# Hybrid GLA/SSD decoder layer: stage 3 of the previous token block woven into stage 2, with sigmoid gates built from exp and ln

## The chip, the cores and the metric

The kernel runs on all 8 cores of one Trainium2 chip. Each core takes one prompt sequence of 2048 tokens and 16 of the 128 sample tokens; the cores exchange nothing. The metric is the device time of the slowest core, in microseconds (us). PE is the matmul engine, PEld its weight load, DVE the vector engine, ACT the activation engine, POOL the general engine, SP the engine that issues most transfers. Every engine works through its own list of instructions in order; semaphores make one wait for another.

## What is computed

One layer runs a gated linear attention branch (GLA) and a Mamba-2 branch (SSD) side by side on the same normalised input, merges them by sigmoid gates and projects the sum.

```python
hn = rmsnorm(x, norm_g)
proj = hn @ w_in
q, k, v, g, a_lr, z, xbc, dt_raw, gate_a, gate_b = split(proj)
o, S_new = gla_recurrence(q, k, v, log_a, S0)        # then rmsnorm, times silu(g)
xbc_c = silu(causal_conv(xbc)); y, h_new = ssd_recurrence(...)   # then times silu(z), rmsnorm
merged = sigmoid(gate_a) * (o @ w_br_gla) + sigmoid(gate_b) * (y @ w_br_ssd)
out = x + merged @ w_out                             # then a final rmsnorm
```

## The kernel before

The prompt is cut into 8 blocks of 256 tokens (`NSC`, `SC`); each block has two halves of 128 tokens for the recurrences. A block goes through four generators; each `yield` in one of them ends a *step*.

- `stage1a`, `stage1b`: normalise and transpose the block (xn, xnT), then the projections: the decay inputs (alr, eb, bpos, enb), k, q, six convolution columns (xbc_raw, cacc), four columns of g and four of z. 22 steps in all. They use PSUM banks 0 and 1.
- `silu_stage`: five Silu activations on the results, 2 steps.
- `stage2`: the two recurrences, 8 steps for each half. Step 1: v product, k transposed, cumulative sums; step 2: cumulative-sum products and masks; step 3: xdt, decays; step 4: score products; step 5: GLA output, its state S_f, norm; step 6: CsT, masked scores, ogT; step 7: SSD output and its state hT_f; step 8: norm and ygT. Banks 2 to 6, handed out in rotation; steps 2 to 3 hold two of the five.
- `stage3`: eight column groups m = 0..7, one step each: 8 branch products into one bank (wbrg with ogT, wbrs with ygT), 16 gate products into another, one Tanh on ACT into the tile tg, a multiply on DVE, an add on POOL into mrgT. Then two steps, one for each 128-token tile: product with wout, residual add into xr, final norm, store.

A step is only a place in program order: the loop interleaves the generators, and each engine's list follows from that order. Before the change the loop runs, for block s, stage 2 of s with stage 1 of s+1 (2 steps to 3), and then stage 3 of s with the silu stage of s+1 (3 to 1). `tg` is one buffer: the next group's Tanh waits until POOL has read the last one. The first block's stage 1 runs before the loop while weights arrive, and the 16 sample tokens follow after the last block. Line 220 is the helper that records matmuls, 228 transposes, 234 activations, 239 and 253 the two-input and fused DVE/POOL operations, 272 transfers.

Of the kernel before, what the change touches and what calls it, by code (L numbers as in the profile page):

```python
# [197 lines left out]
SC = 256  # L198
# [5 lines left out]
class K:  # L204
# [5 lines left out]
    def sb(self, name, shape, dt):  # L210
        return self.st.enter_context(self.nc.sbuf_tensor(name, shape, dt))
# [68 lines left out]
def build_program(with_sample=True, stop=None):  # L280
# [18 lines left out]
    with ExitStack() as st:  # L299
        k = K(nc, P, st)  # L300
        sb, ps = k.sb, k.ps
# [87 lines left out]
        xr = [sb("xr%d" % i, [128, D], F32) for i in range(2)]  # L389
        xn = sb("xn", [128, D], BF16)  # L390
        scrB = sb("scrB", [128, 1024], BF16)
        ATm = scrB[:, 0:512].rearrange("p (h i) -> p h i", h=4)
# [14 lines left out]
        xsT = [sb("xsT%d" % i, [128, 4, SC], F32) for i in range(2)]  # L407
        BT = [sb("BT%d" % i, [128, SC], BF16) for i in range(2)]
        CT = [sb("CT%d" % i, [128, SC], BF16) for i in range(2)]
        vtok = sb("vtok", [128, 2, 512], BF16)  # L410
        dtt = [sb("dtt%d" % i, [128, 2, 8], F32) for i in range(2)]
        latok = [sb("latok%d" % i, [128, 2, 8], F32) for i in range(2)]
        ktok = sb("ktok", [128, 256], BF16)
# [18 lines left out]
        tg = sb("tg", [128, 2, SC], F32)  # L432
        mrgT = sb("mrgT", [128, 8, SC], BF16)
# [147 lines left out]
        def silu_stage(s):  # L581
            pb = s % 2
            sfx = str(pb)
            k.act(xsT[pb][:, :, :], xsT[pb][:, :, :], AF.Silu, ["xsT" + sfx], ["xsT" + sfx])
            k.act(BT[pb][:, :], BT[pb][:, :], AF.Silu, ["BT" + sfx], ["BT" + sfx])
            k.act(CT[pb][:, :], CT[pb][:, :], AF.Silu, ["CT" + sfx], ["CT" + sfx])
            yield
            k.act(gs[pb][:, :, :], gs[pb][:, :, :], AF.Silu, ["gs" + sfx], ["gs" + sfx])
            k.act(zs[pb][:, :, :], zs[pb][:, :, :], AF.Silu, ["zs" + sfx], ["zs" + sfx])
            yield  # L590

        def stage2(s):
# [10 lines left out]
            Mgn = ["Mg", "ATm"]  # L603
            t1 = tmp4
            y1_ = diffs[1]
            for ti in range(2):
                tile_idx = 2 * s + ti
                k.dma("sp", "xr%d" % ti, [(xr[ti][:], xp[tile_idx * 128:(tile_idx + 1) * 128, :])], [], ["xr%d" % ti])
            for ci in range(2):
                sl = slice(ci * 128, (ci + 1) * 128)  # L610
                vn = "vtok%d" % ci
                b, bn = bank(pool=POOL_B)
                k.mmg([(b[:, :], xs_[:, kc, sl], w_in_bf[:, kc, C_V:C_V + 512], kc == 0, kc == 7) for kc in range(8)],
                      wres(C_V, C_V + 512) + [xsn], [bn])
                k.cp("act", vtok[:, ci, :], b[:, :], [bn], [vn])
                ptk = pt[:, 0:256]
                k.trg([(ptk[:, cc * 128:(cc + 1) * 128], k_[:, cc, sl], ident_bf[:]) for cc in range(2)], [kn, "ident_bf"], ["pt"])
                k.cp("act", ktok[:, :], ptk, ["pt"], ["ktok"])
# [44 lines left out]
                for hh in range(2):  # L663
                    pr = slice(64 * hh, 64 * hh + 64)
                    bo, bon = bank(pool=POOL_B)
                    bov = bo[:, 0:256].rearrange("p (c i) -> p c i", c=2)
                    mms = []
                    for cc in range(2):
                        h = 2 * cc + hh
                        mms.append((bov[:, cc, :], vtok[:, ci, h * 128:(h + 1) * 128], ATm[:, h, :], True, False))  # L670
                        mms.append((bov[:, cc, :], S_bf[pr, cc, :], q_[pr, cc, sl], False, True))
                    k.mmg(mms, [vn, "ATm", "S_bf", qn], [bon])
                    k.act(sq[:, 2 * hh:2 * hh + 2, :], bov, AF.Square, [bon], ["sq"])
                    for cc in range(2):
                        k.stt(t1[:, 2 * hh + cc, :], bov[:, cc, :], prm[:, 16 + 2 * cc + hh:17 + 2 * cc + hh], g_[:, 2 * cc + hh, sl], ALU.mult, ALU.mult,
                              [bon, gn, "prm"], ["tmp4"])
                bk, bkn = bank(pool=POOL_B)
                bkv = v4(bk[:, :], 2)
                k.mmg([(bkv[:, cc, :], ktok[:, cc * 128:(cc + 1) * 128], vtok[:, ci, cc * 256:(cc + 1) * 256], True, True) for cc in range(2)],
                      ["ktok", vn], [bkn])  # L680
                for hh in range(2):
                    pr = slice(64 * hh, 64 * hh + 64)
# [32 lines left out]
                for g in range(2):  # L715
# [3 lines left out]
                    mms = []  # L719
                    for hh in range(4):  # L720
                        h = 4 * g + hh
# [4 lines left out]
                    for c2 in range(2):  # L726
                        cc = 2 * g + c2
# [13 lines left out]
                mms = []  # L741
# [11 lines left out]
        def stage3(s):  # L753
            pb = s % 2
            xs_ = xnT[pb]
            xsn = "xnT%d" % pb
            for m in range(8):
                ms = slice(m * 128, (m + 1) * 128)
                bab, babn = bank(pool=POOL_B)
                babv = v4(bab[:, :], 2)  # L760
                mms = [(babv[:, 0, :], wbrg[:, cc, ms], ogT[:, cc, :], cc == 0, cc == 3) for cc in range(4)]
                mms += [(babv[:, 1, :], wbrs[:, cc, ms], ygT[:, cc, :], cc == 0, cc == 3) for cc in range(4)]
                k.mmg(mms, ["wbrg", "wbrs", "ogT", "ygT"], [babn])
                bg, bgn = bank(pool=POOL_B)
                bgv = v4(bg[:, :], 2)
                mms = [(bgv[:, 0, :], w_in_bf[:, kc, C_GA + m * 128:C_GA + (m + 1) * 128], xs_[:, kc, :], kc == 0, kc == 7) for kc in range(8)]
                mms += [(bgv[:, 1, :], w_in_bf[:, kc, C_GB + m * 128:C_GB + (m + 1) * 128], xs_[:, kc, :], kc == 0, kc == 7) for kc in range(8)]
                k.mmg(mms, wres(C_GA + m * 128, C_GA + (m + 1) * 128) + wres(C_GB + m * 128, C_GB + (m + 1) * 128) + [xsn], [bgn])
                k.act(tg[:, :, :], bgv, AF.Tanh, [bgn], ["tg"], scale=0.5)
                k.stt(tg[:, :, :], tg[:, :, :], 1.0, babv, ALU.add, ALU.mult, ["tg", babn], ["tg"])  # L770
                k.tt("pool", mrgT[:, m, :], tg[:, 0, :], tg[:, 1, :], ALU.add, ["tg"], ["mrgT"])
                yield
            for ti in range(2):
                tile_idx = 2 * s + ti
                slot = tile_idx % 2
                xrn = "xr%d" % slot
                rows = slice(tile_idx * 128, (tile_idx + 1) * 128)
                for half in range(2):
                    b, bn = bank(pool=POOL_B)
                    hs = slice(half * 512, (half + 1) * 512)  # L780
                    k.mmg([(b[:, :], mrgT[:, kc, ti * 128:(ti + 1) * 128], wout[:, kc, hs], kc == 0, kc == 7) for kc in range(8)],
                          ["mrgT", "wout0", "wout1"], [bn])
                    k.stt(xr[slot][:, hs], b[:, :], 0.5, xr[slot][:, hs], ALU.mult, ALU.add, [bn, xrn], [xrn])
                k.act(scrB[:, :], xr[slot][:], AF.Square, [xrn], ["ATm", "Mg", "ss1"], accum_out=ss[:, 1:2])
                rstd_from_ss(1, D, 1)
                k.stt(xr[slot][:], xr[slot][:], sm[:, 1:2], fng_rep[:], ALU.mult, ALU.mult, [xrn, "sm1", "fng_rep"], [xrn])
                k.dma("pool", xrn + "_st", [(yp[rows, :], xr[slot][:])], [xrn], [])
                yield
# [8 lines left out]
        def run(gen):  # L797
            for _ in gen:
                pass

        def chain(*gens):
            for gg in gens:
                yield from gg

        def interleave(gp, gf, rp=2, rf=1):
            dp = df = False
            while not (dp and df):
                for _ in range(rp):
                    if not dp:
                        try:  # L810
                            next(gp)
                        except StopIteration:
                            dp = True
                for _ in range(rf):
                    if not df:
                        try:
                            next(gf)
                        except StopIteration:
                            df = True

        nsc = NSC if stop is None else stop[0]
        if nsc > 0 and (stop is None or stop[1] >= 1):
            load_x(0)
            load_x(1)
            late_weights()
            run(stage1a(0))
            run(stage1b(0))
            run(silu_stage(0))
            for s in range(nsc):
                nxt = s + 1 < nsc  # L830
                if stop is None or stop[1] >= 2:
                    interleave(stage2(s), chain(stage1a(s + 1), stage1b(s + 1)) if nxt else iter(()), 2, 3)
                if stop is None or stop[1] >= 3:
                    interleave(stage3(s), silu_stage(s + 1) if nxt else iter(()), 3, 1)

        if lvl >= 3:
            k.dma("sp", "S_f", [(glap.rearrange("(cc p) e -> p cc e", p=128), S_f[:, :, :])], ["S_f"], [])
# [370 lines left out]
```

How the kernel before makes its waits and increments, by code:

```python
        def replay(ename, eng):  # L155
            mysem = sems[ename]
            for o in ops[ename]:
                for (k, v) in o.waits:
                    eng.wait_ge(sems[k], v)
                if o.dma_key is not None:
                    instrs = o.fn(eng)
                    assert len(instrs) == o.dma_n, (len(instrs), o.dma_n)
                    for ins in instrs:
                        ins.then_inc(sems[o.dma_key], 16)
                elif o.fn is None:
                    eng.nop().then_inc(mysem, 1)
                else:
                    ins = o.fn(eng)
                    ins.then_inc(mysem, 1)
```

## Time and profile before

| | us |
|---|---|
| median of 3 runs | 1240.59 (1239.78 to 1243.23) |
| the profiled execution | 1240.2 |
| its span on the slowest core | 1238.6 |
| PE busy | 723.9 (58%) |
| DVE busy | 513.1 (41%) |
| ACT busy | 331.0 (27%) |
| POOL busy | 182.6 (15%) |
| ACT table loads | 20 |

The span is made of a start-up until about 65 us, eight blocks, and the sample tokens from about 1064 us on. No engine is busy for much more than half of the time, so a stretch of the program is as long as its chain of waits; the share of busy time says little, and the timeline of one block says more. All eight cores show the same span within 0.3%.

### The profile page before, as it was taken

The page shows a single profiled execution, that of the slowest core. Times are in us where ns is not written, and L with a number is a line of the kernel's source. Part 1 is how long each engine was busy: PE and PEld are TensorE (multiplying, and loading weights), DVE is VectorE, ACT ScalarE, POOL GpSimd, SP SyncE. Part 2 cuts the span into 40 slices and gives each one's busy share as a digit, 9 for nine tenths or more (in the row PEclk, how much of TensorE's full clock was granted, in tenths as well). Part 3 has the DMA queues.
Part 4 walks back from the last instruction along what each step waited for, and adds up shares of the span by engine and source line. Part 5 has one row for each costly group of instructions (what it writes and reads, how often), then busy time and mean ns, then how long its engine had stood idle before and what let it go on. Part 6 is the DMA issues. An engine that isn't in the chain of part 4 may idle for free.

```text
span 1238.6 us, 14931 instructions; the slowest of 8 cores (1235.2 to 1238.6 us)
## 1 busy us (share of the span) xinstructions
PE 723.9 (58%) x4671; PEld 480.2 (39%) x4671; DVE 513.1 (41%) x1030; ACT 331.0 (27%) x670; POOL 182.6 (15%) x272
## 2 busy tenths in 40 slices
PE   1756685568466756777566846585658548430005
PEld 0443463347234633445344624363346226110001
DVE  1415623572346234533453336523562552223652
ACT  1252332333133223323322332333233331120001
POOL 6010012001200130002100220012001111101211
PEclk9766787688758786769576967796688769765558
DMA  9997003000200020001100020002000200103340
GB/s 146 172 171 127 1 1 102 1 1 1 89 14 1 1 85 18 1 1 49 54 1 1 13 90 1 1 1 69 0 1 1 69 4 1 42 15 77 90 117 2
DMA packets 29613, 50.54 MB, mean 41 GB/s; under 512 B 7098, under 2 KB 18973, under 8 KB 29536
## 3 DMA queue, kind: packets, MB, share of 16 engines
q0 software_dynamic: 17968, 22.60, 10.4%
q1 hardware_dynamic: 10160, 22.80, 6.2%
q10 hardware_dynamic: 1408, 4.20, 1.2%
q8 instruction: 38, 0.62, 0.2%
q14 instruction: 39, 0.32, 0.1%
HBM read 50.60 MB, written 13.30 MB: 52 GB/s over the span
## 4 chain that ended last, share of the span: by engine, by line
PE 31%; DVE 25%; issue 15%; ACT 13%; POOL 8%; DMA 4%; SPq 2%; DVEq 1%; ACTq 1%; POOLq 0%
PE pb L220 28%; DVE tg L253 3%; DVE cacc L253 3%; DVE S_f L239 2%; DVE hT_f L239 2%; POOL mrgT L239 2%; ACT tg L234 2%; POOL xn L245 2%; PE pt L228 2%; POOL sm L239 2%; DVE ygT L253 1%; DVE xr L253 1%; DVEq L159 1%; DVE cacc L248 1%; SPq L272 1%
## 5 line engine op out<-in xcount | busy, mean ns | idle before, releaser
L220 PE MATMUL pb<-xnT,w_in_bf 128*128 128x256 bf16 (+1 forms) x2240 | 345.3, 319 | 100.7 <-ACT xbc_raw L234 31.3
L220 PEld LDWEIGHTS pb<-xnT,w_in_bf 128*128 128x128 bf16 (+1 forms) x2240 | 246.8, 113 | 174.2 <-issue 114.5
L253 DVE SCALAR_TENSOR_TENSOR tg<-tg,pb 128x512 f32<-128x512 f32 (+1 forms) x66 | 45.4, 687 | 167.1 <-ACT tg L234 167.1
L228 PE MATMUL pt<-ident_bf,xn 128*128 128x128 bf16 (+1 forms) x144 | 16.9, 291 | 119.3 <-POOL xn L245 114.9
L239 POOL TENSOR_TENSOR mrgT<-tg 128x256 bf16<-128x256 f32 x64 | 46.3, 724 | 198.1 <-DVE tg L253 198.1
L220 PE MATMUL pb<-wout,mrgT 128*128 128x512 bf16 x256 | 59.9, 395 | 25.8 <-POOL mrgT L239 25.8
L234 ACT ACTIVATE tg<-pb 128x512 f32<-128x512 f32 (+1 forms) x68 | 40.6, 596 | 104.7 <-POOL mrgT L239 72.2
L220 PE MATMUL pb<-scrB,xdt 128*64 128x128 bf16 x128 | 39.5, 308 | 49.4 <-ACT hT_bf L234 40.8
L239 POOL TENSOR_TENSOR tg<-tg,zs 128x512 f32<-128x512 f32 x16 | 21.1, 1320 | 293.6 <-DVE tg L253 293.6
L228 PEld LDWEIGHTS pt<-ident_bf,xn 128*128 128x128 bf16 (+1 forms) x144 | 12.9, 133 | 123.2 <-issue 123.2
L220 PE MATMUL pb<-sq,ones_bf 128*128 128x128 bf16 (+1 forms) x80 | 17.2, 339 | 69.1 <-ACT sq L234 69.0
L234 ACT ACTIVATE xbc_raw<-pb 128x256 f32<-128x256 f32 x48 | 18.4, 384 | 130.2 <-DVE xsT L253 46.4
L253 DVE SCALAR_TENSOR_TENSOR cacc<-xbc_raw,prm,cacc 128x256 f32<-128x256 f32 x96 | 47.8, 498 | 10.2
L234 ACT ACTIVATE hT_bf<-hT_f 64x256 bf16<-64x256 f32 x32 | 13.3, 414 | 131.5 <-DVE hT_f L239 131.5
L220 PE MATMUL pb<-ogT,wbrg 128*128 128x256 bf16 x256 | 41.7, 289 | 11.0 <-DVE ygT L253 11.0
L220 PEld LDWEIGHTS pb<-wout,mrgT 128*128 128x128 bf16 x256 | 25.3, 101 | 58.8 <-issue 32.4
L239 DVE TENSOR_TENSOR xnT<-pt,prm 128x1024 bf16<-128x1024 bf16 x16 | 19.6, 1224 | 68.5 <-PE pt L228 68.5
L234 ACT ACT_TABLE_LOAD x20 | 25.7, 1283 | 81.7 <-PE pb L220 52.3
L253 DVE SCALAR_TENSOR_TENSOR tg<-xsT,dskc,pb 128x128 f32<-128x128 f32 x64 | 22.2, 346 | 59.9 <-PE pb L220 56.5
L253 DVE SCALAR_TENSOR_TENSOR ygT<-tg,prm,pb 128x128 bf16<-128x128 f32 x64 | 22.2, 347 | 53.7 <-ACT pb L234 48.7
L220 PEld LDWEIGHTS pb<-scrB,xdt 128*64 128x64 bf16 x128 | 16.2, 127 | 70.2 <-issue 59.1
L220 PE MATMUL pb<-ygT,wbrs 128*128 128x256 bf16 x256 | 42.1, 291 | 0.0
(199 smaller groups left out, 1173.0 us busy)
## 6 DMA issues: line engine op xcount, KB each, us to landing
xt<-xp SPq DMA_DIRECT2D x16, 512.0 KB, 4.8
xr<-xp SPq DMA_DIRECT2D x16, 512.0 KB, 4.1
yp<-xr POOLq DMA_DIRECT2D x16, 512.0 KB, 3.1
w_in_bf<-w_in POOLq DMA_DIRECT2D x7, 1024.0 KB, 58.9
wout<-w_out POOLq DMA_DIRECT2D x2, 1024.0 KB, 99.6
xt<-sgla SPq DMA_DIRECT2D x8, 256.0 KB, 4.1
glas<-xt ACTq DMA_DIRECT2D x8, 256.0 KB, 3.1
xt<-sssm SPq DMA_DIRECT2D x16, 128.0 KB, 2.9
```

Source lines behind the costliest of these rows:

```text
L159: eng.wait_ge(sems[k], v)
L220: ins = e.matmul(o, lhsT=l, rhs=r, start=s0, stop=s1)
L228: ins = e.transpose(o, i, idn)
L234: return e.activation(out=out, in_=in_, func=func, **kw)
L239: return e.tensor_tensor(out=out, in0=in0, in1=in1, op=op)
L245: return e.tensor_scalar(out=out, in0=in0, scalar1=s1, scalar2=0.0, op0=ALU.mult, op1=ALU.add)
L248: return e.tensor_scalar(out=out, in0=in0, scalar1=s1, scalar2=s2, op0=op0, op1=op1)
L253: return e.scalar_tensor_tensor(out=out, in0=in0, scalar=scalar, in1=in1, op0=op0, op1=op1)
L272: return [e.dma_start(out=o, in_=i) for (o, i) in pairs]
```

## The change

Block s-1's stage 3 is put into the first five steps of block s's stage 2 (one step of stage 2, two of stage 3, five times). The other 11 steps of stage 2 then run with stage 1 of block s+1, one step to two, and the silu stage runs by itself behind them. The last block's stage 3 runs alone after the loop. The gates no longer use Tanh and a factor of one half: sigmoid(x) is computed as exp(-ln(1 + exp(-x))), three activations in place of one, in a tile of its own, `tg3`, again a single buffer. `vtok` shrinks to one buffer, and the load of the residual tile xr moves from the head of stage 2 to the head of stage 3.

```diff
-                k.act(tg[:, :, :], bgv, AF.Tanh, [bgn], ["tg"], scale=0.5)
-                k.stt(tg[:, :, :], tg[:, :, :], 1.0, babv, ALU.add, ALU.mult, ["tg", babn], ["tg"])
-                k.tt("pool", mrgT[:, m, :], tg[:, 0, :], tg[:, 1, :], ALU.add, ["tg"], ["mrgT"])
+                k.act(tg3[:, :, :], bgv, AF.Exp, [bgn], ["tg3"], scale=-1.0)
+                k.act(tg3[:, :, :], tg3[:, :, :], AF.Ln, ["tg3"], ["tg3"], bias=1.0)
+                k.act(tg3[:, :, :], tg3[:, :, :], AF.Exp, ["tg3"], ["tg3"], scale=-1.0)
+                k.tt("dve", tg3[:, :, :], tg3[:, :, :], babv, ALU.mult, ["tg3", babn], ["tg3"])
+                k.tt("pool", mrgT[:, m, :], tg3[:, 0, :], tg3[:, 1, :], ALU.add, ["tg3"], ["mrgT"])
...
-                    k.stt(xr[slot][:, hs], b[:, :], 0.5, xr[slot][:, hs], ALU.mult, ALU.add, [bn, xrn], [xrn])
+                    k.tt("dve", xr[slot][:, hs], b[:, :], xr[slot][:, hs], ALU.add, [bn, xrn], [xrn])
...
-                if stop is None or stop[1] >= 2:
-                    interleave(stage2(s), chain(stage1a(s + 1), stage1b(s + 1)) if nxt else iter(()), 2, 3)
-                if stop is None or stop[1] >= 3:
-                    interleave(stage3(s), silu_stage(s + 1) if nxt else iter(()), 3, 1)
+                g2 = stage2(s) if (stop is None or stop[1] >= 2) else iter(())
+                g3 = stage3(s - 1) if (s > 0 and full) else iter(())
+                g1 = chain(stage1a(s + 1), stage1b(s + 1)) if nxt else iter(())
+                for i in range(5):
+                    steps(g2, 1)
+                    steps(g3, 2)
+                run(g3)
+                interleave(g2, g1, 1, 2)
+                if nxt:
+                    run(silu_stage(s + 1))
+            if full:
+                run(stage3(nsc - 1))
```

What the move does to PE's list, at the head of stage 3 (ogT with wbrg and ygT with wbrs are a group's branch products, xnT with w_in_bf its gate products, pb is the PSUM bank). Before:

```order
L220 MATMUL pb5<-ogT,wbrg 128x256 [waits s_dve]
L220 MATMUL pb5<-ogT,wbrg 128x256 x3
L220 MATMUL pb5<-ygT,wbrs 128x256 x4
L220 MATMUL pb6<-xnT1,w_in_bf 128x256 x16
L220 MATMUL pb2<-ogT,wbrg 128x256 x4
L220 MATMUL pb2<-ygT,wbrs 128x256 x4
L220 MATMUL pb3<-xnT1,w_in_bf 128x256 x16
L220 MATMUL pb4<-ogT,wbrg 128x256 [waits s_act]
```

After, from the second group's gate products on:

```order
L220 MATMUL pb3<-xnT1,w_in_bf 128x256 x15
L220 MATMUL pb4<-tri_f,latok0 128x128 [waits s_dve]
L220 MATMUL pb4<-tri_f,latok0 128x128 x3
L220 MATMUL pb5<-tri_f,latok0 128x128 [waits s_dve]
L220 MATMUL pb5<-tri_f,latok0 128x128 x3
L220 MATMUL pb6<-ogT,wbrg 128x256 [waits s_act]
L220 MATMUL pb6<-ogT,wbrg 128x256 x3
L220 MATMUL pb6<-ygT,wbrs 128x256 x4
L220 MATMUL pb2<-xnT1,w_in_bf 128x256 [waits s_dve]
```

Step 2's products (tri_f with latok0) now stand between groups 1 and 2 and hold banks 4 and 5; group 2's gate products go into bank 2, in which group 1's branch products lay until DVE read them.

On ACT, at the same place. Before (tg is the gate tile, gs0 and zs0 are two of the five Silus of the next block, and the other three stand further up among the gates):

```order
L234 ACTIVATE tg<-pb6 128x512 [waits s_pe,s_dve,s_pool]
L234 ACTIVATE gs0<-gs0 128x1024
L234 ACTIVATE zs0<-zs0 128x1024 [waits s_act]
L234 ACTIVATE tg<-pb3 128x512 [waits s_pe,s_dve,s_pool]
L234 ACTIVATE tg<-pb5 128x512 [waits s_pe,s_dve,s_pool]
L234 ACTIVATE scrB,ss<-xr0 128x1024 [waits s_dve]
L234 ACTIVATE scrB,ss<-xr1 128x1024 [waits s_dve,s_act,s_pool]
L234 ACTIVATE vtok<-pb5 128x512 [waits s_pe]
L234 ACTIVATE ktok<-pt 128x256 [waits s_pe]
L234 ACTIVATE xn,ss<-xt0 128x1024 [waits d16]
```

After:

```order
L234 ACTIVATE zs0<-pb0 128x256 [waits s_pe,s_act]
L234 ACTIVATE xsT0<-xsT0 128x1024
L234 ACTIVATE BT0<-BT0 128x256
L234 ACTIVATE CT0<-CT0 128x256
L234 ACTIVATE gs0<-gs0 128x1024
L234 ACTIVATE zs0<-zs0 128x1024 [waits s_act]
L234 ACTIVATE vtok<-pb3 128x512 [waits s_pe]
L234 ACTIVATE ktok<-pt 128x256 [waits s_pe]
L234 ACTIVATE tg3<-pb6 128x512 [waits s_pe]
L234 ACTIVATE tg3<-tg3 128x512 [waits s_act] x2
L234 ACTIVATE tg3<-pb3 128x512 [waits s_pe,s_dve,s_pool]
L234 ACTIVATE tg3<-tg3 128x512 [waits s_act] x2
```

All five Silus, vtok and ktok now stand ahead of the first gate, and each gate is three activations, the first of which waits for POOL's read of the gate before.

## Rows read from the trace of the kernel before

**Rows 1.** Stretches: stretch, length, busy PE, PEld, DVE, ACT, POOL, PEclk, DMA, GB/s.

```profile
415.50:448.80 33.30, 30.20 (x224) 22.99 (x225) 6.89 (x10) 10.65 (x16) 6.53 (x10) 0.93 0.00 1
...
470.00:490.00 20.00, 11.95 (x72) 7.12 (x72) 11.31 (x27) 9.33 (x19) 0.19 (x1) 0.67 0.00 1
...
505.00:530.00 25.00, 17.99 (x132) 12.98 (x131) 18.10 (x41) 9.25 (x23) 1.48 (x3) 0.91 0.00 1
```

**Rows 2.** Timeline, third block, PE: start, length, what, [idle before, releaser].

```profile
412.43 1.92 PE L220 MATMUL pb<-xnT,w_in_bf 128*128 128x256 bf16 x8
...
417.17 3.35 PE L220 MATMUL pb<-xnT,w_in_bf 128*128 128x256 bf16 x16
...
421.22 1.91 PE L220 MATMUL pb<-xnT,w_in_bf 128*128 128x256 bf16 x16
...
441.94 7.07 PE L220 MATMUL pb<-wout,mrgT 128*128 128x512 bf16 x32 [3.09 <-POOL mrgT L239]
```

**Rows 3.** Timeline, third block's stage 3: gate chain on ACT, DVE and POOL.

```profile
412.73 0.83 ACT L234 ACTIVATE pb<-pb 128x256 f32<-128x256 f32 x2 [0.83 <-PE pb L220]
...
424.43 0.60 ACT L234 ACTIVATE tg<-pb 128x512 f32<-128x512 f32 x1 [1.89 <-POOL mrgT L239]
425.20 0.69 DVE L253 SCALAR_TENSOR_TENSOR tg<-tg,pb 128x512 f32<-128x512 f32 x1 [1.80 <-ACT tg L234]
...
426.10 0.72 POOL L239 TENSOR_TENSOR mrgT<-tg 128x256 bf16<-128x256 f32 x1 [1.76 <-DVE tg L253]
...
426.91 0.60 ACT L234 ACTIVATE tg<-pb 128x512 f32<-128x512 f32 x1 [1.89 <-POOL mrgT L239]
```

**Rows 4.** Timeline, ACT: a z copy, then the first block's Silus from load to end.

```profile
414.44 0.38 ACT L234 ACTIVATE zs<-pb 128x256 bf16<-128x256 f32 x1 [0.88 <-PE pb L220]
...
66.17 1.28 ACT L234 ACT_TABLE_LOAD   x1
...
71.67 1.05 ACT L234 ACTIVATE xn<-xt 128x1024 bf16<-128x1024 f32 x1
```

**Rows 5.** Timeline, ACT: an Ln and the Exp that depends on it.

```profile
528.03 1.25 ACT L234 ACTIVATE pb<-pb 128x512 f32<-128x512 f32 x2
```

**Rows 6.** Timeline, stage 2 with stage 1: pieces that the change moves.

```profile
456.82 0.65 POOL L636 TENSOR_SCALAR_AFFINE_SELECT tmp<-tmp 128x512 f32<-128x512 f32 x1
...
458.13 0.19 POOL L248 TENSOR_SCALAR sm<-ss 128x1 f32<-128x1 f32 x1
...
471.23 1.28 ACT L234 ACT_TABLE_LOAD   x1 [0.81 <-PE pb L220]
...
474.19 0.26 ACT L234 ACTIVATE Btok<-pt 128x128 bf16<-128x128 bf16 x1
...
476.61 0.52 ACT L234 ACTIVATE dtt<-dtt 128x16 f32<-128x16 f32 x2
...
480.59 0.86 ACT L234 ACTIVATE sq<-pb 128x256 bf16<-128x256 f32 x2
...
485.52 1.48 DVE L239 TENSOR_TENSOR CsT<-rs,CT 64x512 bf16<-64x512 f32 x2
...
506.84 1.89 PE L220 MATMUL pb<-w_in_bf,xnT 128*128 128x512 bf16 x8
...
519.89 0.48 DVE L253 SCALAR_TENSOR_TENSOR CT<-xbc_raw,prm,cacc 128x256 bf16<-128x256 f32 x1
...
524.00 1.72 DVE L253 SCALAR_TENSOR_TENSOR tmp<-pb,prm,gs 128x128 f32<-128x128 f32 x4 [2.17 <-PE pb L220]
```

**Rows 7.** Timeline, last block, which has no stage 1 beside it.

```profile
964.74 1.89 PE L220 MATMUL pb<-w_in_bf,xnT 128*128 128x512 bf16 x8
...
979.49 0.29 PE L220 MATMUL pb<-CT,BT 64*128 64x128 bf16 x2
...
1029.60 0.60 ACT L234 ACTIVATE tg<-pb 128x512 f32<-128x512 f32 x1
...
1049.59 7.07 PE L220 MATMUL pb<-wout,mrgT 128*128 128x512 bf16 x32 [3.08 <-POOL mrgT L239]
```

More of the change, by code:

```diff
@@ L409, in build_program @@
         CT = [sb("CT%d" % i, [128, SC], BF16) for i in range(2)]
-        vtok = sb("vtok", [128, 2, 512], BF16)
+        vtok = sb("vtok", [128, 1, 512], BF16)
+        tg3 = sb("tg3", [128, 2, SC], F32)
         dtt = [sb("dtt%d" % i, [128, 2, 8], F32) for i in range(2)]
@@ L605, in stage2 @@
             y1_ = diffs[1]
-            for ti in range(2):
-                tile_idx = 2 * s + ti
-                k.dma("sp", "xr%d" % ti, [(xr[ti][:], xp[tile_idx * 128:(tile_idx + 1) * 128, :])], [], ["xr%d" % ti])
             for ci in range(2):
                 sl = slice(ci * 128, (ci + 1) * 128)
-                vn = "vtok%d" % ci
+                vn = "vtok"
                 b, bn = bank(pool=POOL_B)
@@ L614, in stage2 @@
                       wres(C_V, C_V + 512) + [xsn], [bn])
-                k.cp("act", vtok[:, ci, :], b[:, :], [bn], [vn])
+                k.cp("act", vtok[:, 0, :], b[:, :], [bn], [vn])
                 ptk = pt[:, 0:256]
@@ L669, in stage2 @@
                         h = 2 * cc + hh
-                        mms.append((bov[:, cc, :], vtok[:, ci, h * 128:(h + 1) * 128], ATm[:, h, :], True, False))
+                        mms.append((bov[:, cc, :], vtok[:, 0, h * 128:(h + 1) * 128], ATm[:, h, :], True, False))
                         mms.append((bov[:, cc, :], S_bf[pr, cc, :], q_[pr, cc, sl], False, True))
@@ L678, in stage2 @@
                 bkv = v4(bk[:, :], 2)
-                k.mmg([(bkv[:, cc, :], ktok[:, cc * 128:(cc + 1) * 128], vtok[:, ci, cc * 256:(cc + 1) * 256], True, True) for cc in range(2)],
+                k.mmg([(bkv[:, cc, :], ktok[:, cc * 128:(cc + 1) * 128], vtok[:, 0, cc * 256:(cc + 1) * 256], True, True) for cc in range(2)],
                       ["ktok", vn], [bkn])
@@ L756, in stage3 @@
             xsn = "xnT%d" % pb
+            for ti in range(2):
+                tile_idx = 2 * s + ti
+                k.dma("sp", "xr%d" % ti, [(xr[ti][:], xp[tile_idx * 128:(tile_idx + 1) * 128, :])], [], ["xr%d" % ti])
             for m in range(8):
@@ L828, in build_program, with steps @@
             run(silu_stage(0))
+            full = stop is None or stop[1] >= 3
+            def steps(gen, n):
+                for _ in range(n):
+                    try:
+                        next(gen)
+                    except StopIteration:
+                        return False
+                return True
             for s in range(nsc):
                 nxt = s + 1 < nsc
-                if stop is None or stop[1] >= 2:
-                    interleave(stage2(s), chain(stage1a(s + 1), stage1b(s + 1)) if nxt else iter(()), 2, 3)
-                if stop is None or stop[1] >= 3:
-                    interleave(stage3(s), silu_stage(s + 1) if nxt else iter(()), 3, 1)
+                g2 = stage2(s) if (stop is None or stop[1] >= 2) else iter(())
[10 more added lines that the diff above has]
+                run(stage3(nsc - 1))
         if lvl >= 3:
```

## The prediction, made before the changed kernel ran

> **What bounds the kernel now.** I read the table of stretches first, then the timeline of the third block across all engines. A block has two parts. In stage 3, PE is the bound: the stretch runs at a granted clock of 0.93 [rows 1], and once it is warm a group's 16 gate products take 1.91 us, against 3.35 at the lower of the two levels of the clock, 1.2 GHz [rows 2]. With 0.44 us for each of the two sets of four branch products, a group is one every 2.62 us. The gates keep up: from one Tanh to the next, through DVE's multiply and POOL's add, is 426.91 - 424.43 = 2.48 us [rows 3]. So stage 3 is tight already, and only by 0.14 us a group. In stage 2 beside stage 1 nothing is full; clocks are 0.67 and 0.91 there with PE busy 60% and 72% [rows 1], and the length is a chain through all engines.
>
> I measure everything between two marks. E is the end of ACT's last Ln and Exp for step 8 of a block's second half (413.56 in the third block [rows 3]); W is the start of the wout product (441.94 [rows 2]). E to W is 28.4 us. The idea of the change is to fill the gaps of stage 2 with stage 3. The question is whether stage 3, woven in, still takes 28.4 us.
>
> **E to W, changed.** Four terms.
>
> First, the wait for the first gate. ACT now does the Silus before it. After E, PE makes two z products of 1.92 us from 412.43 on [rows 2], so the second z copy ends about 412.43 + 3.8 + 0.4 = 416.7 [rows 4]. The table load, five Silus, vtok and ktok take 71.67 - 66.17 = 5.5 us in the first block, where they stand in the same order [rows 4]. Then Exp and Ln need their table again, 1.28. That gives 423.5, or E + 10.0.
>
> Second, the chain of a group. The gate is now Exp, Ln, Exp, each waiting for the one before. A dependent Ln and Exp of the same width take 1.25 us together [rows 5]; I take 1.3 with the hand-over, on top of the 2.48: 3.8 us. `tg3` is one buffer, so no two groups overlap. Seven links are 26.6 us. PE alone would need 2.62 a group; it is no longer the bound.
>
> Third, the last group to W: the same three activations, multiply, add and hand-over, 4.0 us.
>
> Fourth, stalls that come from the banks. Step 2 holds two of the five banks until step 3 releases them. By the changed order, the gate products of groups 2, 3 and 6 then go into a bank that is free only after DVE's multiply of the group before, and PE executes in order. From the end of that multiply the way through POOL to the next gate is 426.91 - 425.89 = 1.0 us [rows 3]; the way through PE is 1.91 plus two hand-overs of about 0.1, so 1.1 more, or at 1.2 GHz (3.35) 2.5 more, three times. Group 4's gate products need the bank that ACT's first `rs` frees, behind group 3's last Exp, in a run of five activations that takes 476.61 - 474.19 = 2.4 us [rows 6]; this costs 2.0 more, or 4.2 at 1.2 GHz. At 1.2 GHz a whole group is 5.0 us of products and groups 5 and 7 lose 1.2 each as well. Sum: 5.3 us with PE at 2.4 GHz, 14.1 at 1.2. The waits are of the kind between which PE stood at 0.67 and at 0.91 [rows 1]; that is two thirds of the time at the lower level in the one stretch and a fifth in the other, and between them I take one third: 8.2 us.
>
> E to W becomes 10.0 + 26.6 + 8.2 + 4.0 = 48.8 us, **20.4 more** than now.
>
> **W to the next E, changed.** Steps 1 to 5 of the first half leave this part. What they put on its chain: the two masks on POOL in front of the norm of xn, 458.13 - 456.82 = 1.3; the five activations before the dt chain, 2.4; sq to S_f, 485.52 - 480.59 = 4.9; the table load 1.28, paid in the first part now [rows 6]: 9.9. Also, the second half's steps 3 and 4 stand before the last convolution and no longer behind it: 524.00 - 520.37 = 3.6 [rows 6]. Back come two z products and their copies ahead of the last norm, 1.8 [rows 2], and the second half's v product ahead of the q products and the convolutions, 1.9 [rows 6]. Net **9.8 less**. Bounds: at most steps 1 to 5 as they run alone, 979.49 - 964.74 = 14.7 us [rows 7]; at least 6.4, if the wout products start at 1.2 GHz after PE's wait for mrgT (two column halves at 1.77 more each, from the 7.07 [rows 2]).
>
> The xr load is issued over 40 us before its use and costs nothing on SP; the POOL store waits for the same DVE results as before. The multiply as a two-input operation instead of a fused one, the wout add without the 0.5, and `vtok` in one buffer (its reader, step 5, is long past when step 1 of the other half writes) I cost at nothing.
>
> **The ends.** Block 0 runs its first five steps with nothing beside them: 14.7 - 9.8 = 4.9 more. The last stage 3 runs alone with the longer chain: 7 x 3.8 + 4.0 = 30.6 against 1049.59 - 1029.60 = 20.0, less one table load: 9.3 more [rows 7]. Together 14.2.
>
> **The sum.** Seven times (20.4 - 9.8) = 74.2, plus 14.2: 88 us. Against the profiled execution's 1240.2, which is 0.4 under the median of the three runs, the forecast is **1329 us**.
>
> **Rivals.**
> *PE stays at 2.4 GHz*: stalls of 5.3, E to W 45.9, so 7 x 7.7 + 14.2 = 68 more: **1308**. For it: gaps of PE would be about 2 us, and 505 to 530 shows 0.91 with such gaps [rows 1].
> *PE falls to 1.2 GHz for good*: E to W 54.7 (26.3 more), and the other part gives back only 6.4: 7 x 19.9 + 14.2 = 154: **1394**. Against it: at that level PE would be nearly gapless in stage 3, and in gapless work it rose within the first two groups [rows 2].
> A rule beside this rival: the Trainium skill, "TensorE: Matmul & The Clock Gate", section "A second HAM failure mode: psum-queue depth-cycling", says that a kernel which cycles through its PSUM banks can idle PE for moments between groups so that the clock swings between its two levels and throughput falls. Rows of this kernel show such swings in stage 2, at 0.67 and 0.91; none yet in stage 3, where it stands at 0.93. By that rule the time would lie between the last two figures.
> *Stage 2 gives back all of its five steps*: 14.7 and not 9.8, with the bank stalls of the first rival: 7 x 2.8 + 9.3 = 29: **1269** (block 0 then pays nothing).
> *Not slower*: PE runs far enough ahead that no bank wait lies on the chain. E to W is then 40.6, 12.2 more, and with 14.7 given back a block is 2.5 shorter: -17.5 + 9.3 = -8: **1232**. This decides as soon as a block's second part shrinks by more than its first grows, which is at 12.2 us. Against it: gate products 2 and 3 visibly wait for DVE in the changed order, and only 9.9 us of the five steps were on the chain.
> *The change does not do what it says*, because Exp and Ln load tables in turn: the trace shows Exp and Ln of the decay inputs without a load between them (20 loads in all, two a block), so I give it almost nothing.
>
> **Chances.** Forecast, between about 1315 and 1360: 0.45. PE at 2.4 GHz, 1290 to 1315: 0.20. PE at 1.2 GHz: 0.12. All five steps given back, 1250 to 1290: 0.13. Not slower: 0.10, of which 0.06 faster by over 0.3% (what a measurement here can tell from no change) and 0.04 the same. The range that leaves out about 2 in 10 goes from 1265 to 1375.
>
> **What would show it.** In the timeline after: the first gate's Exp about 10 us behind E; Exp to Exp at 3.8 us or more within groups that have no bank wait, with POOL as releaser; 5 to 6 us before groups 2, 3, 4 and 6, with PE released by DVE or ACT at their gate products; PE busy share in that stretch well under the present 0.9 and a clock between 0.67 and 0.95; W to E near 91 us against 101. The prediction is wrong if groups follow each other in under 3.5 us, or if the stretch from W to E shrinks by 13 us or more.

## The result, and the profile after

The changed kernel takes **1361.7 us** (median of 9 runs, 1358.6 to 1371.7) against 1241.6 of the kernel before on the same chip: 1.096 times as long, with an interval of 1.093 to 1.100. The forecast was 1329. The profiled execution took 1365.4 us; the span of its slowest core is 125 us longer than before, the mean span of its eight cores 120 us (1357.4 for 1237.1).

The page of the changed kernel, its span and its busy times:

```profile
span 1363.8 us, 15169 instructions; the slowest of 8 cores (1351.0 to 1363.8 us)
PE 779.1 (57%) x4671; PEld 497.9 (37%) x4671; DVE 515.3 (38%) x1030; ACT 409.5 (30%) x796; POOL 181.1 (13%) x272
```

ACT has 78 us more work: 128 activations of 0.63 us more, and two table loads less. PE has the same 4671 matmuls as before and is busy 55 us longer with them: part of its products ran at a lower clock (0.702 in the mean of this core, 0.734 before). Neither engine is near full, so the added span is a longer chain from engine to engine.

The stretches of the third block, E to W and W to the next E (columns as in [rows 1]):

```profile
448.70:500.30 51.60, 36.10 (x253) 26.98 (x252) 10.51 (x21) 25.48 (x43) 6.96 (x10) 0.86 0.00 1
500.30:594.00 93.70, 55.59 (x308) 32.90 (x309) 45.77 (x96) 23.55 (x53) 10.56 (x18) 0.64 0.09 34
```

E to W was 28.4 us and is 51.5; W to the next E was 101.0 and is 93.8. In the first stretch ACT is busy for 25.5 us of 51.6 and PE for 36.1, and neither bounds it. The timeline of that stretch shows why (start, length, what, [idle before, releaser]; `tg` is the trace's name for the tile tg3 too):

```profile
447.90 0.83 ACT L234 ACTIVATE pb<-pb 128x256 f32<-128x256 f32 x2 [0.83 <-PE pb L220]
...
451.62 1.28 ACT L234 ACT_TABLE_LOAD   x1
...
453.81 1.91 PE L220 MATMUL pb<-xnT,w_in_bf 128*128 128x256 bf16 x16
...
456.86 0.37 ACT L234 ACTIVATE ktok<-pt 128x256 bf16<-128x256 bf16 x1
...
457.25 1.28 ACT L234 ACT_TABLE_LOAD   x1
...
458.54 0.60 ACT L234 ACTIVATE tg<-pb 128x512 f32<-128x512 f32 x1
...
459.23 1.35 ACT L234 ACTIVATE tg<-tg 128x512 f32<-128x512 f32 x2
...
460.76 0.69 DVE L239 TENSOR_TENSOR tg<-tg,pb 128x512 f32<-128x512 f32 x1 [7.40 <-ACT tg L234]
...
461.65 0.72 POOL L239 TENSOR_TENSOR mrgT<-tg 128x256 bf16<-128x256 f32 x1 [17.27 <-DVE tg L239]
...
462.46 0.60 ACT L234 ACTIVATE tg<-pb 128x512 f32<-128x512 f32 x1 [1.88 <-POOL mrgT L239]
...
465.51 1.91 PE L220 MATMUL pb<-xnT,w_in_bf 128*128 128x256 bf16 x16 [1.92 <-DVE tg L239]
...
467.62 0.60 ACT L234 ACTIVATE tg<-pb 128x512 f32<-128x512 f32 x1 [3.12 <-POOL tg L634]
...
470.67 3.04 PE L220 MATMUL pb<-xnT,w_in_bf 128*128 128x256 bf16 x16 [2.38 <-DVE tg L239]
...
474.20 0.60 ACT L234 ACTIVATE tg<-pb 128x512 f32<-128x512 f32 x1 [4.53 <-PE pb L220]
...
477.24 0.60 PE L220 MATMUL pb<-ogT,wbrg 128*128 128x256 bf16 x4 [2.57 <-DVE tg L239]
...
478.13 3.56 PE L220 MATMUL pb<-xnT,w_in_bf 128*128 128x256 bf16 x16
...
481.90 0.60 ACT L234 ACTIVATE tg<-pb 128x512 f32<-128x512 f32 x1 [3.36 <-PE pb L220]
...
488.86 3.29 PE L220 MATMUL pb<-xnT,w_in_bf 128*128 128x256 bf16 x16 [2.67 <-DVE tg L239]
...
492.36 0.60 ACT L234 ACTIVATE tg<-pb 128x512 f32<-128x512 f32 x1 [4.50 <-PE pb L220]
...
496.29 0.60 ACT L234 ACTIVATE tg<-pb 128x512 f32<-128x512 f32 x1 [1.88 <-POOL mrgT L239]
...
500.26 9.59 PE L220 MATMUL pb<-wout,mrgT 128*128 128x512 bf16 x32 [0.34 <-POOL mrgT L239]
```

Groups are counted from 0. From the first gate's Exp to the second's, 462.46 - 458.54 = 3.92 us, is one serial loop: Exp, Ln and Exp on ACT, the multiply on DVE, the add on POOL, and only then the next Exp, since there is one tile. [Rows 3] had 2.48 there. The gates of groups 2, 3, 4 and 6 come later than that, 5.16, 6.58, 7.70 and 6.54 us behind the one before: PE waits for DVE's multiply of the group before, 1.9 to 2.7 us each time, at the gate products of groups 2, 3 and 6 and at the branch products of group 4 (477.24). Three of the four gate products (470.67, 478.13, 488.86) then take 3.0 to 3.6 us in place of 1.91, and the gate's Exp waits for them. (At 467.62 the trace names a POOL operation on another tile as releaser; it ends at 467.47 and the gate product at 467.42, so the two cannot be told apart there.) The wout product takes 9.59 in place of 7.07 [rows 2]. The granted clock in the stretches of the three slow gate products stood near its lower level of 1.2 GHz, which is 0.50 of the full 2.4; it is the column behind POOL:

```profile
470.60:473.70 3.10, 3.03 (x17) 2.38 (x18) 0.00 (x0) 0.00 (x0) 0.73 (x1) 0.61 0.00 0
478.10:481.70 3.60, 3.60 (x20) 2.58 (x19) 0.00 (x0) 0.44 (x1) 0.00 (x0) 0.53 0.02 5
488.80:492.10 3.30, 3.24 (x17) 2.34 (x18) 0.68 (x2) 0.00 (x0) 0.72 (x1) 0.56 0.00 0
```

### The profile page after: what moved, and what is told of

It reads as the page before. It is cut to its first block, busy times and chain, and to the rows that moved or that the text cites. A ratio compares the mean times of both kernels' runs of the same rounds, so it can differ in the third digit from the quotient of the medians.

```text
span 1363.8 us, 15169 instructions; the slowest of 8 cores (1351.0 to 1363.8 us)
## 1 busy us (share of the span) xinstructions
PE 779.1 (57%) x4671; PEld 497.9 (37%) x4671; DVE 515.3 (38%) x1030; ACT 409.5 (30%) x796; POOL 181.1 (13%) x272
## 4 chain that ended last, share of the span: by engine, by line
PE 36%; DVE 18%; ACT 18%; issue 13%; POOL 7%; DMA 4%; SPq 2%; DVEq 1%; ACTq 1%; POOLq 0%
PE pb L220 34%; ACT tg L234 8%; DVE tg L239 3%; DVE cacc L253 3%; POOL mrgT L239 2%; PE pt L228 1%; POOL sm L239 1%; POOL xn L245 1%; DVE xr L239 1%; SPq L272 1%; DVE cacc L248 1%; DVE S_f L239 1%; ACT scrB L234 1%; DVE hT_f L239 1%; ACT sq L234 1%
## 5 line engine op out<-in xcount | busy, mean ns | idle before, releaser
L220 PE MATMUL pb<-xnT,w_in_bf 128*128 128x256 bf16 (+1 forms) x2240 | 376.7, 338 | 117.8 <-DVE tg L239 54.3
L220 PEld LDWEIGHTS pb<-xnT,w_in_bf 128*128 128x128 bf16 (+1 forms) x2240 | 260.1, 119 | 211.8 <-issue 140.5
L239 DVE TENSOR_TENSOR tg<-tg,pb 128x512 f32<-128x512 f32 x64 | 44.0, 687 | 293.6 <-ACT tg L234 244.5
L234 ACT ACTIVATE tg<-pb 128x512 f32<-128x512 f32 (+1 forms) x68 | 40.6, 597 | 190.2 <-PE pb L220 118.2
L234 ACT ACTIVATE tg<-tg 128x512 f32<-128x512 f32 x128 | 80.7, 631 | 12.0 <-ACT tg L234 0.4
L220 PE MATMUL pb<-wout,mrgT 128*128 128x512 bf16 x256 | 76.0, 470 | 9.5 <-POOL mrgT L239 9.2
L253 DVE SCALAR_TENSOR_TENSOR cacc<-xbc_raw,prm,cacc 128x256 f32<-128x256 f32 x96 | 46.5, 484 | 10.2
L220 PEld LDWEIGHTS pb<-wout,mrgT 128*128 128x128 bf16 x256 | 29.1, 116 | 56.1 <-issue 38.8
L220 PEld LDWEIGHTS pb<-sq,ones_bf 128*128 128x128 bf16 x80 | 7.1, 121 | 100.9 <-issue 100.9
L220 PE MATMUL pb<-w_in_bf,xnT 128*128 128x8 bf16 (+1 forms) x256 | 40.6, 300 | 0.0
## 6 DMA issues: line engine op xcount, KB each, us to landing
wout<-w_out POOLq DMA_DIRECT2D x2, 1024.0 KB, 101.0
```

Source lines behind the costliest of these rows:

```text
L220: ins = e.matmul(o, lhsT=l, rhs=r, start=s0, stop=s1)
L234: return e.activation(out=out, in_=in_, func=func, **kw)
L239: return e.tensor_tensor(out=out, in0=in0, in1=in1, op=op)
L253: return e.scalar_tensor_tensor(out=out, in0=in0, scalar=scalar, in1=in1, op0=op0, op1=op1)
```

## The experiments

The theories after the result: **A**, the three activations are a serial chain on a single tile, and bank waits hang at its end; **B**, the weave itself costs, whatever the gate; **C**, the bank waits alone cost. Every run's timeline was read between the marks E and W:

| run | time, us | E to W (mean of the woven blocks) | W to next E (mean of six) | E to W of the last stage 3 |
|---|---|---|---|---|
| before | 1241.6 | 28.4 | 100.3 | 28.3 |
| changed | 1361.7 | 51.2 | 92.8 | 39.5 |
| woven, Tanh | 1239.8 | 36.3 | 92.5 | 29.0 |
| new gates, old order | 1345.7 | 38.8 | 102.8 | 39.2 |
| changed, two gate tiles | 1301.3 | 44.2 | 92.9 | 29.6 |
| changed, banks apart | 1304.4 | 41.4 | 93.7 | 39.5 |
| changed, both | 1248.4 | 35.6 | 93.0 | 32.7 |
| woven, Tanh, banks apart | **1207.0** | 31.1 | 91.8 | 28.3 |
| the same, two tiles | 1206.7 | 30.9 | 92.1 | 29.3 |
| old order, Tanh, Silus behind | 1247.0 | 28.6 | 101.1 | 28.4 |
| woven, Tanh, banks apart, Silus woven | 1232.4 | 33.8 | 92.6 | 28.5 |
| changed, banks apart, two activations | 1253.8 | 35.9 | 93.3 | 33.4 |

### The weave alone: the old Tanh gate in the new order

```diff
-                k.act(tg3[:, :, :], bgv, AF.Exp, [bgn], ["tg3"], scale=-1.0)
-                k.act(tg3[:, :, :], tg3[:, :, :], AF.Ln, ["tg3"], ["tg3"], bias=1.0)
-                k.act(tg3[:, :, :], tg3[:, :, :], AF.Exp, ["tg3"], ["tg3"], scale=-1.0)
-                k.tt("dve", tg3[:, :, :], tg3[:, :, :], babv, ALU.mult, ["tg3", babn], ["tg3"])
+                k.act(tg3[:, :, :], bgv, AF.Tanh, [bgn], ["tg3"], scale=0.5)
+                k.stt(tg3[:, :, :], tg3[:, :, :], 1.0, babv, ALU.add, ALU.mult, ["tg3", babn], ["tg3"])
```

(The wout add gets its factor 0.5 back.)

> The changed order with the old gate (one Tanh, multiply with +1, half in the residual add). Theory A (the serial gate chain): the link from gate to gate falls from 3.92 to about 2.5 us, 7 links a block are 10 us less; Tanh and the Exp of steps 3 and 5 may need two more table loads a block (2.6 us), and bank waits stay. 7 blocks at 5 to 8 us less and the last stage 3 at 11 less: 1295 to 1315 us. Theory B (the weave itself costs, whatever the gate is): over 1340. Theory C (the bank waits cost, not the chain): over 1340 as well.

Measured: 1239.8 us, ratio 0.9988 (0.9978 to 0.9998). B and C fall as sole causes. A missed too, and on the other side: it left 55 to 75 us with the weave, and the weave breaks even. All of the loss, 122 us, goes with the gates. What A had left out is, first, that the first and the last group get shorter as well (by 1.6 and 1.4 us in the mean of the seven blocks), and second, the clock. The bank wait itself adds the same to a link with either gate: 3.72 us against the bare 2.48 in groups 3 and 6 here, 5.16 against 3.92 in group 2 above, 1.24 both times. What goes is the slow gate products behind the waits. The woven Tanh kernel, third block, at the gate products that waited longest above, and group 4's gate product in the second block:

```profile
430.85 1.91 PE L220 MATMUL pb<-xnT,w_in_bf 128*128 128x256 bf16 x16 [0.94 <-DVE tg L253]
...
442.63 1.91 PE L220 MATMUL pb<-xnT,w_in_bf 128*128 128x256 bf16 x16 [0.61 <-DVE tg L253]
...
307.05 3.48 PE L220 MATMUL pb<-xnT,w_in_bf 128*128 128x256 bf16 x16 [0.69 <-ACT rs L234]
```

PE waits 0.9 and 0.6 us where it waited 2.4 and 2.7, and the products behind the waits run at 1.91. In five of the seven blocks, though not in the third, group 4's gate product still takes 3.2 to 3.5. Summed over a block, the gate products of the changed kernel take 4.3 us more than 1.91 each, those of the woven Tanh kernel 1.0 (means of the seven blocks).

### The gates alone: three activations in the old order

The same edit the other way round, in the kernel before, with the five Silus behind stage 3.

> The old order with the three-activation gates, on the single tile tg; the silu stage stands behind stage 3 and no longer between its groups, so that tables don't alternate. Theory A: each of the 8 stage 3 becomes as long as the last one of the changed kernel, 39.5 against 28.3 us from the last Ln/Exp to the wout product, so 8 x 11 = 90 us, and the Silus behind it up to 4 us a block: 1325 to 1360. Theory B: the gates hide behind PE, under 1275. Theory C: between, since no bank is held there: about 1240 to 1290.

Measured: 1345.7 us, ratio 1.0845 (1.0827 to 1.0863), as A has it. The gates stand 3.92 us apart, each released by POOL, and the wout product stands behind a long wait:

```profile
471.60 0.60 ACT L234 ACTIVATE tg<-pb 128x512 f32<-128x512 f32 x1 [1.89 <-POOL mrgT L239]
...
475.51 0.60 ACT L234 ACTIVATE tg<-pb 128x512 f32<-128x512 f32 x1 [1.88 <-POOL mrgT L239]
...
479.60 9.89 PE L220 MATMUL pb<-wout,mrgT 128*128 128x512 bf16 x32 [6.97 <-POOL mrgT L239]
```

This run has a second edit, the place of the Silus, so a control was made with that edit alone and Tanh gates:

> The kernel before with one edit: the five Silus run behind stage 3 and not among its gates (as they had to in the run with the new gates in the old order). Tanh gates. It tells what of that run's 105 us belongs to the gates. Theory A: the Silus cost about 5.5 us of ACT in front of the next block's first copies, of which stage 3's own time gets little back: 1260 to 1285 us, so the gates alone cost 60 to 85. Rival: the Silus are covered by wout's products: 1240 to 1250, and the gates cost all of the 105.

Measured: 1247.0 us, ratio 1.0039 (1.0024 to 1.0054). The rival was right: the Silus behind stage 3 cost 5 us in all and not some 20 to 40. So the gates cost 1345.7 - 1247.0 = **98.7 us** without any weave. In E to W that is 10.2 us a block: 7 x (3.92 - 2.48) = 10.1 for the links, 1.4 more behind the last gate (4.15 for 2.73), 1.3 less before the first. W to the next E is 1.7 longer too; wout takes 8.4 to 9.9 us in the last five of those blocks, in place of the 7.07 that it takes with Tanh.

### The two cures: a second tile, and banks of their own

```diff
+                tg3b, tgn = (tg3, "tg3") if m % 2 == 0 else (bpos, "bpos")
```

> The changed kernel with two gate tiles in turn (tg3 and bpos, which is idle while stage 3 runs), so that the next group's Exp no longer waits for POOL's read. Banks as they are. Theory A: where a group also waits for its bank (groups 2, 3, 4, 6) nothing changes; groups 1, 5, 7 start up to 1.9 us earlier, and the last stage 3 gains some 7: 1320 to 1345. Theory B: no change, 1355 to 1368. Theory C (banks alone): no change either, since the bank is freed by the same multiply.

Measured: 1301.3 us, ratio 1.0484 (1.0466 to 1.0501); more gain than A expected, none expected by B and C. Its third block:

```profile
441.88 0.60 ACT L234 ACTIVATE tg<-pb 128x512 f32<-128x512 f32 x1
...
443.83 0.58 ACT L234 ACTIVATE bpos<-pb 128x512 f32<-128x512 f32 x1
...
448.97 0.60 ACT L234 ACTIVATE tg<-pb 128x512 f32<-128x512 f32 x1 [3.12 <-POOL tg L634]
...
452.01 1.91 PE L220 MATMUL pb<-xnT,w_in_bf 128*128 128x256 bf16 x16 [2.38 <-DVE tg L239]
...
454.40 0.60 ACT L234 ACTIVATE bpos<-pb 128x512 f32<-128x512 f32 x1 [3.40 <-PE pb L228]
```

Where no bank is in the way two gates now stand 1.95 us apart. Where one is, the step is still over 5 us: 3 activations, multiply, gate product, next activation is a loop through PE that a second tile doesn't open. The last stage 3, which has no such waits, lost nearly all of its excess (39.5 to 29.6).

```diff
+        POOL_C = (0, 1, 2, 3)
-                bab, babn = bank(pool=POOL_B)
+                bab, babn = bank(pool=POOL_C)
...
+                pool2[0] = (4, 5, 6)
                 for i in range(5):
                     steps(g2, 1)
                     steps(g3, 2)
```

Stage 3 takes banks 0 to 3 (stage 1 is not there during the weave), stage 2 takes 4 to 6 while it is woven.

> The changed kernel with PSUM banks 0 to 3 for stage 3 (0 and 1 are idle while stage 1 does not run) and 4 to 6 for the woven steps of stage 2, so that gate products no longer wait for the multiply of the group before or for a held bank. One gate tile as before. Theory A: the stalls of about 10 us a block shrink to about 1, if PE's clock lets it keep up: 5 to 9 us a block, 1295 to 1330. Theory B: no change, 1355 to 1368. Theory C: almost all of the loss goes, 1260 to 1290.

Measured: 1304.4 us, ratio 1.052 (1.0495 to 1.0545), as A has it. Its third block is the bare chain:

```profile
446.01 0.60 ACT L234 ACTIVATE tg<-pb 128x512 f32<-128x512 f32 x1 [1.88 <-POOL mrgT L239]
...
449.94 0.60 ACT L234 ACTIVATE tg<-pb 128x512 f32<-128x512 f32 x1 [1.89 <-POOL mrgT L239]
...
466.34 0.60 ACT L234 ACTIVATE tg<-pb 128x512 f32<-128x512 f32 x1 [1.88 <-POOL mrgT L239]
...
470.26 0.60 ACT L234 ACTIVATE tg<-pb 128x512 f32<-128x512 f32 x1 [1.88 <-POOL mrgT L239]
```

All links but two of the seven are 3.92 (the two are 4.20 and 4.36), released by POOL, and no gate product takes more than 1.91 in any of the seven blocks. Both cures together:

> The changed kernel with both cures at once: gate tile alternates between two tiles, and the woven stage 3 takes banks 0 to 3 while stage 2 takes 4 to 6. Theory A (chain of one tile, made longer by bank waits that hang at its end): neither is left, so a group is bounded by PE's products, about 2.6 us, against 3.92 with one tile and banks apart; E to W near 33 us, W to E near 93 as before the cures, a period of 126 to 128 us: 1230 to 1265 us. Rival D (the three activations cost ACT's own time, which delays stage 2's activations and the other engines with them, whatever the tiles): stays above 1280.

Measured: 1248.4 us, ratio 1.0051 (1.0035 to 1.0067). A was right, and D, which wanted over 1280, fell. What is left above the same kernel with Tanh (1206.7, below) is 41.6 us: 4.7 in each of seven stretches E to W, 3.4 in the last stage 3, 0.9 in each of six stretches W to E. Of the 4.7, the first gate comes 1.2 us later and the last group needs 1.5 more, so a cure of the links leaves the ends of the chain. The other 2.0 are links: with four banks a group's branch products go into the bank of two groups before, and PE still waits for that group's multiply at groups 2 and 6, here at group 2 of the second block:

```profile
309.17 0.60 PE L220 MATMUL pb<-ogT,wbrg 128*128 128x256 bf16 x4 [1.46 <-DVE tg L239]
```

### One activation fewer

The changed kernel with the banks apart, and one line less (its gates are logarithms and not sigmoids; it only shows the time):

```diff
-                k.act(tg3[:, :, :], tg3[:, :, :], AF.Exp, ["tg3"], ["tg3"], scale=-1.0)
```

> The changed kernel with the banks apart and one gate tile, and of the gate's three activations the last Exp left out (the gates are then logarithms and not sigmoids). Theory A: every activation on the chain costs its own 0.67 us a group, 8 groups in each of 8 blocks: 64 x 0.67 = 43 us under the 1304 of the run with three, so 1256 to 1268, gates 3.25 apart. Rival (the loss is one of the function tables or of what stands around the gates, not of the count of dependent activations): above 1285.

Measured: 1253.8 us, 50.6 less than with three; A, and a little more than A. From its third block:

```profile
428.55 0.60 ACT L234 ACTIVATE tg<-pb 128x512 f32<-128x512 f32 x1
429.24 0.63 ACT L234 ACTIVATE tg<-tg 128x512 f32<-128x512 f32 x1
431.75 0.60 ACT L234 ACTIVATE tg<-pb 128x512 f32<-128x512 f32 x1 [1.88 <-POOL mrgT L239]
```

A link is 3.20 us, 0.72 shorter and not 0.67: the activation's 0.63 and the hand-over between two dependent ones. With three activations it is 3.92, with one (Tanh) 2.48: the chain pays for each one alike.

### The weave without what spoils it

> The woven order with the old Tanh gates, and the banks apart (stage 3 in 0 to 3, woven stage 2 in 4 to 6). With Tanh in the changed order the gates stood 2.5, 4.0, 3.7, 5.4, 2.6, 3.7 and 2.6 us apart, 24.6 in all. If the excess over 2.6 us is bank waits, as theory A has it, seven blocks lose 6.4 us each: 1190 to 1210 us, faster than both kernels. Rival (the waits hide other work that would stand there anyway, or the stretch is bounded by PE's own products of both stages): 1225 to 1240.

Measured: **1207.0 us, ratio 0.9717 (0.9702 to 0.9733)**, faster than both kernels, as A has it. The stretch E to W of its third block, and what is left of a wait in it:

```profile
408.60:439.60 31.00, 29.54 (x253) 24.59 (x252) 10.53 (x21) 15.37 (x26) 6.98 (x10) 0.97 0.00 1
```

```profile
425.23 0.60 ACT L234 ACTIVATE tg<-pb 128x512 f32<-128x512 f32 x1 [2.02 <-PE pb L220]
...
425.72 0.27 ACT L234 ACTIVATE Btok<-pt 128x128 bf16<-128x128 bf16 x1
...
426.01 1.28 ACT L234 ACT_TABLE_LOAD   x1
...
428.96 0.59 ACT L234 ACTIVATE rs<-pb 64x512 f32<-64x512 f32 x1
...
429.58 0.60 ACT L234 ACTIVATE tg<-pb 128x512 f32<-128x512 f32 x1
```

PE is busy 29.5 us of 31.0 at a granted clock of 0.97: the stretch is bounded by PE's own products again, and now carries five steps of stage 2 as well. One link is far above PE's 2.62, 4.35 us at group 4, where ACT itself is full with the decays of step 3.

> As the run before it (woven, Tanh, banks apart), and the gate tile alternates between two tiles. A Tanh chain is 2.48 us a group and PE needs 2.62, so theory A expects PE to be the bound and the second tile to bring nothing: within 6 us of the run before it. If a hidden wait on the single tile is left, it is faster by more than 6 us.

Measured: 1206.7 us, the same; A was right that a Tanh chain needs no second tile.

> Woven order, Tanh gates, banks apart, and the five Silus of the next block no longer ahead of the first gate: the first three go behind groups 0 and 1, the other two behind groups 2 and 3. Theory A: the stretch from E to W starts with 8.2 us until the first gate, of which 3.8 are the Silus; behind the gates they fit into ACT's waits (0.9 us at group 2, 1.9 at group 4) only in part. E to W 27 to 29 us in place of 31.0: 1180 to 1195. Rival: PE's own products bound that stretch, so that an earlier first gate brings nothing: 1200 to 1210.

```diff
                     steps(g2, 1)
                     steps(g3, 2)
+                    steps(gsl, 1)
...
-                if nxt:
-                    run(silu_stage(s + 1))
```

Measured: 1232.4 us, ratio 0.9934 (0.9912 to 0.9957): 25 us *worse* than with the Silus in front, and both theories missed. From its third block, whose E is at 416.59:

```profile
423.75 1.28 ACT L234 ACT_TABLE_LOAD   x1 [2.04 <-PE pb L220]
425.04 0.60 ACT L234 ACTIVATE tg<-pb 128x512 f32<-128x512 f32 x1
...
433.52 0.60 ACT L234 ACTIVATE tg<-pb 128x512 f32<-128x512 f32 x1 [2.02 <-PE pb L220]
434.01 1.05 ACT L234 ACTIVATE gs<-gs 128x1024 bf16<-128x1024 bf16 x1
434.96 1.05 ACT L234 ACTIVATE zs<-zs 128x1024 bf16<-128x1024 bf16 x1
...
439.76 0.60 ACT L234 ACTIVATE tg<-pb 128x512 f32<-128x512 f32 x1
```

The first gate comes at E + 8.45 as before (8.2): it waits for PE's first gate product and then for a table load, which the Silus used to bring in time. The Silus in front had been covered by PE's work. Behind group 3 they are not covered: they stand on ACT with the decays, and the link there grows from 4.35 to 6.24. That is 1.9 of the 2.7 us that E to W has grown by; for the rest, and for 0.9 us in W to the next E, no run was made.

### The loss and the gain in one chain of runs

From 1247.0 (old order, Silus behind) the weave with banks apart brings 40.0 us (to 1207.0). Sharing the banks costs 32.8 of it with Tanh (1239.8). The new gates cost 97.4 with the banks apart (1207.0 to 1304.4), as without the weave (98.7). Both together cost 24.5 beyond their sum (1361.7 - 1304.4 - 32.8). About 23 of it are gate products below the full clock: 4.3 us a block with the new gates and 1.0 with Tanh, over seven blocks, and none in either kernel with the banks apart.

## Why the prediction was right or wrong, by its steps

The direction and the place were right; the sum was 33 us too low.

- **First gate at E + 10.0**: 9.8 in the third block (9.5 in the mean). Right, as a time and as a reason: ACT works without a gap from the load at 451.62 to this Exp. But the Silus don't cost what they take. Group 0's gate product ends at E + 7.0 anyway (453.81 + 1.91), and with the new gates in the old order, where no Silu stands in front, the first gate comes at E + 7.4. So the Silus, vtok, ktok and the load cost 2.4 us there, and PE's products cover the rest.
- **Chain of 3.8 a link, 4.0 behind the last**: 3.92 and 3.97. Right; the runs with one, two and three activations show it.
- **Stalls 8.2, between 5.3 and 14.1**: in the third block the seven links add up to 37.7 us, 10.3 above 7 x 3.92. The groups were right (2, 3, 4 and 6), though at group 4 the trace has PE waiting for DVE's multiply and not for ACT's `rs`. The term was mis-sized: I took a third of the way to the lower clock. Three of the four late gate products took 3.0 to 3.6 us, nearer to the 3.35 of 1.2 GHz than to 1.91: group 2 paid 1.2 us (my 1.1 at 2.4 GHz), groups 3 and 6 paid 2.7 and 2.6 (my 2.5 at 1.2 GHz), group 4 paid 3.8 (between my 2.0 and 4.2), groups 5 and 7 nothing. The granted clock of the third block's stretch is 0.86, 0.94 with the banks apart, and 0.97 in both kernels with Tanh. The time lies between the rivals' 1308 and 1394. The Trainium skill, "TensorE: Matmul & The Clock Gate", section "A second HAM failure mode: psum-queue depth-cycling", says that PE idling for moments between groups as it goes through its banks makes the clock swing. The trace agrees for the new gates (0.53 to 0.61 behind such waits) and less for Tanh, where the same banks left one slow gate product in five of seven blocks.
- **W to E, 9.8 less**: 7.6 less. Mis-sized within its bounds (14.7, 6.4; the lower one is 6.3 by its own terms, 9.8 - 2 x 1.77). The condition that I named for the small end came true: wout takes 9.59 us. With the banks apart and Tanh, wout takes 7.07 and the stretch is 8.5 shorter, so 0.9 of the missing 2.2 goes with the state in which PE comes out of the first part. The other 1.3 stays open; no run was made for it.
- **The ends**: block 0 paid 5.0 on the slowest core (162.4 - 157.4; predicted 4.9). That it fits is luck: the mean of the eight cores is 2.7, and the woven Tanh kernel, whose block 0 is the same, has this E at 158.0. The last stage 3 paid 11.2 (predicted 9.3: links of 3.92, two of them 4.2), and the work behind its W 2.2, where I had nothing.
- **The sum**, against spans: 5.0 + 6 x 15.3 + 22.7 - 7.6 + 11.2 + 2.2 = 125 us, where 22.7 - 7.6 is the last block and 15.3 the mean growth of the period of the six others (1238.6 to 1363.8). Of the 37 us above my 88, 33 are the 4.7 in each of seven blocks, 2.0 of it from the stalls and 2.2 from W to E, the two mis-sized terms; 4 are the end.
- **The rivals.** *Not slower* rested on a step that the runs bear out: without bank waits E to W was to be 40.6, and with the banks apart it is 41.4. It fell by both its conditions: in the changed kernel the bank waits do lie on the chain (51.2), and of the 14.7 us back from stage 2 no woven run gave more than 8.5, which is also what *stage 2 gives back all of its five steps* fell by. *The change loads tables in turn*: Exp, Ln and Exp run without a load between them, 18 loads in all.

What the prediction didn't see: it asked whether stage 3 slows down by more than stage 2 gives back, and not which of its two edits does it. They oppose each other: the weave is worth 40 us, and the gates and the shared banks cost 155.

## What to carry to other kernels

Price a longer chain on a single buffer by links times its added length, not by the engine's load: 0.72 us for each dependent activation over 64 groups is 46 us, and taking one out gave 50.6, while ACT was 31% busy. When two stages are woven, give each its own PSUM banks before judging the weave: an in-order PE waits for the bank that the slowest reader holds, and the longer the reader's chain, the longer that wait was here (0.9 us against 2.4) and the more products behind it ran at a low clock. And when a change holds two edits, run each alone: here the good one was hidden behind the bad one.

## What the runs showed of the hardware

A table load showed as 1.28 us and nothing around it: ktok ends at 457.23, the load starts at 457.25, and the Exp starts at 458.54, 0.01 behind its end (rows of the changed kernel above). The Trainium skill, "ScalarE: Activation LUTs", section "What ACT_TABLE_LOAD costs", adds about 1380 ns of drain to 1283 ns of load for every switch; no such time stands on either side of the load here, and the trace decides.

Tanh followed the Silus without a load in the woven Tanh kernel with the banks apart (the last Silu at 415.09, Tanh at 416.78), and followed the decays' Exp without one as well (429.58 above), but the Exp behind Tanh took one (426.01 above): three loads a block there, against two with the new gates.

PE's products ran slow after waits that look small, and not by one wait alone. In the changed kernel a gate product after 2.38 us of waiting took 3.04 us (470.67); with two tiles one after the same 2.38 us took 1.91 (452.01). The wout product took 7.07 us after a wait of 3.09 [rows 2] and 8.75 after 3.12 in the sixth block of the same kernel, 9.89 after one of 6.97, and 9.59 in the changed kernel after only 0.34, at the end of a stretch at 0.86.
